# Emitting the bias, spatial-weight and depthwise-weight setup behind the first group's attention part in an eight-core encoder step

## The chip, the cores and the metric

The kernel runs on all 8 NeuronCores of one Trainium2 chip, the same program on each with its own data. The metric is the device time in microseconds of the slowest core. Each core has five instruction streams: TensorE (PE), ScalarE (ACT), VectorE (DVE), GpSimd (POOL) and SyncE (SP, which here only issues DMAs). They run in order, each by itself, and wait for each other at semaphores. POOL issues DMAs too, on a queue of its own.

## What is computed

One step of a two-layer streaming encoder. Layer 0 has differential attention (4 heads) beside a gated MLP with a causal 128 x 128 position mixing; layer 1 is a Conformer convolution of width 31. Each core takes 2 prompt sequences of 2048 frames and 1 sample stream of 16 frames. The parts of the reference for which the setup in question prepares data:

```python
bias = rel_bias[_t5_bucket(k_pos[None, :] - q_pos[:, None])]          # 32 buckets x 4 heads
s = s + jnp.transpose(bias, (2, 0, 1)).astype(jnp.float32)[None, :, None]
s = jnp.where(allowed[None, None, None], s, -jnp.inf)
p = jax.nn.softmax(s, axis=-1)
...
wm = jnp.where(causal[None], w_s, 0).astype(v.dtype)                  # 4 x 128 x 128
s = jnp.einsum('gij,bnjgc->bnigc', wm, vp) + b_s.T[None, None, :, :, None]
...
c = lax.conv_general_dilated(ctx, w_dw[:, None, :], window_strides=(1,),   # w_dw: 31 x 1024
                             padding='VALID', feature_group_count=C_WIDTH) + b_dw
```

## The kernel before

**How the order comes about.** The Python code calls `S.add(engine, fn, r=keys, w=keys)` for every instruction (L54 on). Each engine runs its instructions in the order in which they were added. `Sched` derives the waits from the keys: who reads a key waits for its last writer; who writes a key waits for its last writer and for all readers since. A key names a buffer or a part of one, and two accesses to different parts of a buffer are held apart only as far as their keys differ. A DMA also waits for the DMA sixteen before it on SP, since 16 semaphores are used in turn.

**The buffers.** `T` is a scratch of six slots of 128 x 512 float32, with keys `("T", 0)` to `("T", 5)`. The setup uses it, and so do the attention part, the gates and layer 1. `BT` holds the 12 bias blocks, `wmT` the four masked and transposed mixing matrices, `wdwT` the transposed depthwise weights, `blk31` a block constant.

**The program, in order of emission.**
1. x of the first two tiles, the identity, column vectors and broadcast rows, on SP; the lambda product on VectorE (L293 to L299).
2. The bias setup (L301 on): the table `rel_bias` and a copy of its row 15 into slot 0, a one-hot matrix into slot 1, per head a broadcast into slot 2, a matmul to `pA` or `pB`, a copy to slot 3 or 4, a DMA of 192 KB to the DRAM scratch `gd_scr`, two skewed loads back from it (`tdf`, `tpf`) into slot 5, and three VectorE instructions that write `BT` (L330 to L332). Two mask tables are loaded into slot 5 with head 0.
3. The spatial weights (L334 on): a triangle into slot 0, four loads of `w_s` into slots 1 and 2, transposes (L340), and four VectorE instructions (L341). Then the depthwise weights: two loads into slots 3 and 4, eight transposes (L348) and copies (L349), and `blk31`.
4. The weight loads on POOL's queue: 7 DMAs for `w0`, 2 for `wo0`, and 28 that convert layer 1's weights into the DRAM scratches `w1s_scr` and `wo1s_scr`.
5. `emit_A(parts)` for the two tiles of group 0, the attention part: statistics of x (ACT L393, POOL L382 and L383), the scaled copy `xs` or `qkb` (VectorE L395), transposes (L404), `xnT` (L407), projections K, V and Q (L453), stores of K and V through slots 0 and 1 (`ko`, `vo`), transposes into `qT` and `KT` (L493, L494).
6. The loop over 16 groups of two tiles: `load_group` and `prefetch_w1` on SP, then `emit_rest`: G0 (a projection of the gate), the QK and PV products of each head between the other gate steps, the output projection, then `l1_group`, into which the attention part of the next group is woven.
7. The sample stream.

QK reads all of `BT` (from item 2), the mixing step G4 reads `wmT`, and `dgbuild` of layer 1 reads `wdwT` and `blk31` (item 3). The attention part (item 5) reads none of them.

Of the kernel before, what the change touches and what calls it, by code (L numbers as in the profile page):

```python
# [13 lines left out]
ALU = mybir.AluOpType  # L14
# [133 lines left out]
def build_program(n_prompt_tiles=NTILE, do_sample=True, nseq=2):  # L148
    nc = bass.Bass("TRN2", target_bir_lowering=False)
    S = Sched()  # L150
    st = ExitStack()

    def din(name, shape, dt=F32):
        return nc.dram_tensor(name, shape, dt, kind="ExternalInput")
# [9 lines left out]
    rb_d = din("rel_bias", [32, 4])  # L164
# [9 lines left out]
    ws_d = din("w_s0", [4, 128, 128])  # L174
# [4 lines left out]
    wdw_d = din("w_dw1", [31, D])  # L179
# [22 lines left out]
    gd_d = nc.dram_tensor("gd_scr", [4, 128, 384], F32)  # L202
# [36 lines left out]
    T = sb("T", [128, 6, 512], F32)  # L239
# [7 lines left out]
    pA = ps("pA", [128, 512], F32)  # L247
    pB = ps("pB", [128, 512], F32)
# [17 lines left out]
    _skip = set(os.environ.get("KSKIP", "").split(","))  # L266
# [32 lines left out]
    S.add("dve", lambda e: e.tensor_scalar(stt[:, 5:6], stt[:, 4:5], -0.2, None, ALU.add), r=["lam3"], w=["nlam"])  # L299
    NLAM = stt[:, 5:6]  # L300

    if "bias" not in _skip:
        rbt = T[0:32, 0, 0:4]
        rb15 = T[0:32, 0, 4:8]
        rb8 = T[0:32, 0, 8:12]
        oh = T[0:32, 1, 0:384]
        lhb = T[0:32, 2, :]
# [7 lines left out]
        for h in range(4):
            pbank = pA if h % 2 == 0 else pB
            pk = "pA" if h % 2 == 0 else "pB"
            S.add("pe", lambda e, h=h, pb=pbank: e.matmul(pb[:, 0:384], lhb[:, h * 128:(h + 1) * 128], oh, start=True, stop=True), r=[("T2", h), "T1"], w=[pk])
            gsb = T[:, 3 + (h % 2), 0:384]
            gk = ("T", 3 + (h % 2))  # L320
            S.add("dve", lambda e, pb=pbank, g=gsb: e.tensor_copy(g, pb[:, 0:384]), r=[pk], w=[gk])
            dma("sp", gd_d.ap()[h], gsb, r=[gk], w=[("gd", h)])
            tdf = T[:, 5, 0:128]
            tpf = T[:, 5, 128:256]
            dma("sp", tdf, bass.AP(gd_d, h * 128 * 384 + 127, [[383, 128], [1, 128]]), r=[("gd", h)], w=["T5a"])
            dma("sp", tpf, bass.AP(gd_d, h * 128 * 384 + 255, [[383, 128], [1, 128]]), r=[("gd", h)], w=["T5b"])
            if h == 0:
                dma("sp", T[:, 5, 256:384], cmp_d.ap(), w=["T5c"])
                dma("sp", T[:, 5, 384:512], cms_d.ap(), w=["T5d"])
            S.add("dve", lambda e, h=h, a=tdf: e.tensor_tensor(BT[:, h, :], a, T[:, 5, 256:384], ALU.add), r=["T5a", "T5c"], w=[("BT", h)])  # L330
            S.add("dve", lambda e, h=h, a=tdf: e.tensor_tensor(BT[:, 8 + h, :], a, T[:, 5, 384:512], ALU.add), r=["T5a", "T5d"], w=[("BT", 8 + h)])
            S.add("dve", lambda e, h=h, a=tpf: e.tensor_copy(BT[:, 4 + h, :], a), r=["T5b"], w=[("BT", 4 + h)])  # L332

    if "ws" not in _skip:  # L334
        dma("sp", T[:, 0, 0:128], ctri_d.ap(), r=["T0a", "T0b", "T0c"], w=["T0tri"])
        for g in range(4):
            wsl = T[:, 1 + (g % 2), 0:128]
# [5 lines left out]
    if "wdw" not in _skip:
        dma("sp", T[0:31, 3, :], wdw_d.ap()[:, 0:512], r=[("T", 3)], w=[("T", 3)])
        dma("sp", T[0:31, 4, :], wdw_d.ap()[:, 512:1024], r=[("T", 4)], w=[("T", 4)])
        for c in range(8):
            src = T[0:31, 3 + c // 4, (c % 4) * 128:(c % 4 + 1) * 128]
            S.add("pe", lambda e, a=src: e.transpose(pM[:, 0:31], a, idf[0:31, 0:31]), r=[("T", 3 + c // 4), "idf"], w=["pM"])  # L348
            S.add("dve", lambda e, c=c: e.tensor_scalar(wdwT[:, c, :], pM[:, 0:31], 0.5, None, ALU.mult), r=["pM"], w=[("wdwT", c)])  # L349
        dma("sp", blk31[:, :], cblk_d.ap(), w=["blk31"])  # L350
# [697 lines left out]
```

How the kernel before makes its waits and increments, by code:

```python
        def run(ename, eng):  # L125
            waited = {}
            for op in self.ops[ename]:
                for d in sorted(op.deps, key=lambda d: d.val):
                    k = id(d.sem)
                    if waited.get(k, 0) < d.val:
                        eng.wait_ge(d.sem, d.val)
                        waited[k] = d.val
                if op.fn is None:
                    continue
                ins = op.fn(eng)
                if op.dma:
                    ins.then_inc(op.sem, 16)
                elif op.needed:
                    ins.then_inc(op.sem, 1)
```

## Time and profile before

| | us |
|---|---|
| median of 2 runs (3995.55 and 4006.83) | 4001.19 |
| the profiled execution, its own time | 4006.56 |
| its span, on the slowest core (core 3) | 4004.7 |
| spans of its other cores | 3970.8 to 3996.9 |
| busy in the span: PE / PEld | 2543.9 (64%) / 1679.5 (42%) |
| busy in the span: DVE / ACT / POOL | 1140.9 (28%) / 1105.5 (28%) / 1046.6 (26%) |
| chain that ended last: PE / ACT / issue / DVE / DMA / POOL | 48% / 13% / 12% / 11% / 8% / 5% |

The profile shows one execution on its slowest core. PEld is the load of matmul weights, which overlaps PE. The chain is followed back from the last instruction, at each step to what released it; "issue" is time in which an engine waited for nothing that the profile shows. The busy shares are averages over 4 ms and say little about a stretch at the start, so the rows below are nearly all of the first 330 us. A timeline row gives the start and the time of an instruction (or of several alike, "x8"), its engine and line, and in brackets the idle time before it and what ended it. SPq is the issue of a DMA on SP; the time in such a row is that of the issue, not of the transfer.

### The profile page before, as it was taken

What the parts mean: (1) busy time and instruction counts of PE and PEld (TensorE: products, weight loads), DVE (VectorE), ACT (ScalarE), POOL (GpSimd) and SP (SyncE); (2) the same over time, 40 slices, a digit from 0 to 9 for tenths busy, and PEclk for the clock granted to TensorE, in tenths of its full rate; (3) what the DMA queues carried; (4) which work ended last, traced back from release to release, by engine and by line L of the source; (5) the groups of instructions that cost most, each with busy time, mean ns of one, the idle gap of its engine ahead of it and who ended that gap; (6) DMA issues with size and microseconds to landing.
All of it is one profiled execution on the core that took longest, in us unless ns stands there. A gap on an engine that the chain in (4) does not pass through costs nothing.

```text
span 4004.7 us, 78403 instructions; the slowest of 8 cores (3970.8 to 4004.7 us)
## 1 busy us (share of the span) xinstructions
PE 2543.9 (64%) x30272; PEld 1679.5 (42%) x30272; DVE 1140.9 (28%) x2328; ACT 1105.5 (28%) x2457; POOL 1046.6 (26%) x1344
## 2 busy tenths in 40 slices
PE   0157676766666667676656666766776666776163
PEld 0025353535344445544434343535453444555142
DVE  0142423232322323232232323232323233222121
ACT  0022213132323324142222223232314233241131
POOL 2122323232222222222232323222222222222311
PEclk9978787878778787877878787878787787878566
DMA  9801112121112011120111111111211120111411
GB/s 130 92 37 54 64 49 69 49 69 49 69 33 74 25 58 48 49 69 33 63 48 56 53 59 44 58 61 49 69 49 69 41 77 17 55 37 61 63 37 55
DMA packets 107999, 224.01 MB, mean 56 GB/s; under 512 B 46333, under 2 KB 64413, under 8 KB 107633
## 3 DMA queue, kind: packets, MB, share of 16 engines
q1 hardware_dynamic: 58401, 196.98, 15.0%
q0 software_dynamic: 49232, 22.02, 5.1%
q8 instruction: 245, 4.01, 0.4%
q14 instruction: 121, 0.99, 0.1%
HBM read 206.18 MB, written 43.26 MB: 62 GB/s over the span
## 4 chain that ended last, share of the span: by engine, by line
PE 48%; ACT 13%; issue 12%; DVE 11%; DMA 8%; POOL 5%; SPq 1%; DVEq 1%; ACTq 1%; POOLq 0%
PE pB L750 7%; PE pS L750 6%; PE pA L453 4%; PE pB L453 4%; PE pA L723 4%; PE pS L723 4%; PE pO L599 3%; DMA wo1c<-wo1s_scr 3%; ACT PT L584 3%; PE pA L634 2%; PE pS L579 2%; ACT T L825 2%; PE pA L844 2%; PE pB L634 2%; PE pB L723 2%
## 5 line engine op out<-in xcount | busy, mean ns | idle before, releaser
L453 PE MATMUL pA<-w,xnT 128*128 128x512 bf16 x928 | 313.1, 498 | 98.8 <-DVE qkb L472 83.9
L728 POOL TENSOR_TENSOR dgc<-blk,wdwT 128x992 bf16<-128x992 f32 x136 | 265.5, 1961 | 399.7 <-PE pB L750 207.1
L453 PE MATMUL pB<-w,xnT 128*128 128x512 bf16 x920 | 306.6, 493 | 53.3 <-DVE qkb L472 48.2
L750 PE MATMUL pB<-uT,dgc 32*32 32x256 bf16 (+1 forms) x8432 | 279.9, 293 | 59.0 <-DVE PT L741 55.0
L599 PE MATMUL pO<-VA,PT 128*128 128x130 bf16 x2312 | 234.7, 265 | 78.3 <-ACT PT L584 77.7
L579 PE MATMUL pS<-qT,KT 64*128 64x128 bf16 x1562 | 202.5, 251 | 120.6 <-ACT PT L584 117.4
L750 PEld LDWEIGHTS pB<-uT,dgc 32*32 32x32 bf16 x8432 | 233.9, 102 | 101.2 <-issue 73.6
L750 PE MATMUL pS<-uT,dgc 32*32 32x256 bf16 (+1 forms) x8432 | 238.9, 265 | 37.4 <-DVE PT L741 32.5
L584 ACT ACTIVATE PT<-pS 128x512 bf16<-128x512 f32 (+3 forms) x454 | 241.3, 535 | 42.2 <-PE pS L579 11.7
L599 PEld LDWEIGHTS pO<-VA,PT 128*128 128x128 bf16 x2312 | 197.7, 122 | 123.9 <-issue 112.2
L750 PEld LDWEIGHTS pS<-uT,dgc 32*32 32x32 bf16 x8432 | 207.4, 91 | 65.3 <-issue 52.2
L453 PEld LDWEIGHTS pA<-w,xnT 128*128 128x128 bf16 x928 | 110.3, 123 | 257.3 <-issue 219.0
L382 POOL TENSOR_SCALAR stt<-stt 128x1 f32<-128x1 f32 (+1 forms) x132 | 25.4, 192 | 718.9 <-ACT xs L393 324.6
L723 PE MATMUL pS<-PT,w1c 128*128 128x256 bf16 (+1 forms) x1632 | 185.2, 270 | 39.2 <-ACT ysq L757 39.2
L723 PE MATMUL pA<-PT,w1c 128*128 128x256 bf16 (+1 forms) x1088 | 153.6, 304 | 69.7 <-ACT ysq L757 44.6
L579 PEld LDWEIGHTS pS<-qT,KT 64*128 64x128 bf16 x1562 | 117.5, 107 | 185.3 <-issue 164.1
L453 PEld LDWEIGHTS pB<-w,xnT 128*128 128x128 bf16 x920 | 106.7, 121 | 197.4 <-issue 150.5
L723 PEld LDWEIGHTS pS<-PT,w1c 128*128 128x128 bf16 x1632 | 153.4, 98 | 68.3 <-issue 51.8
L822 POOL TENSOR_TENSOR T<-T,PT 128x256 f32<-128x256 f32 (+1 forms) x136 | 108.7, 827 | 240.1 <-DVE T L819 240.1
L844 PE MATMUL pA<-wo1c,yb 128*128 128x256 bf16 x528 | 91.5, 347 | 116.7 <-POOL yb L832 38.9
L756 ACT ACTIVATE yb<-pB,cols 128x256 bf16<-128x256 f32 (+1 forms) x68 | 31.9, 469 | 461.6 <-PE pB L750 461.6
L579 PE MATMUL pM<-qT,KT 64*128 64x128 bf16 x750 | 108.9, 253 | 76.7 <-ACT PT L584 75.7
(193 smaller groups left out, 4045.5 us busy)
## 6 DMA issues: line engine op xcount, KB each, us to landing
w1c<-w1s_scr SPq DMA_DIRECT2D x136, 768.0 KB, 4.4
wo1c<-wo1s_scr SPq DMA_DIRECT2D x68, 512.0 KB, 4.6
xg<-x SPq DMA_DIRECT2D x32, 512.0 KB, 4.9
y<-T SPq DMA_DIRECT2D x32, 512.0 KB, 2.9
ko<-T SPq DMA_DIRECT2D x32, 256.0 KB, 2.1
vo<-T SPq DMA_DIRECT2D x32, 256.0 KB, 2.4
w<-w_in POOLq DMA_DIRECT2D x7, 1024.0 KB, 35.4
w1s_scr<-w_in POOLq DMA_DIRECT2D x24, 256.0 KB, 65.2
```

Source lines behind the costliest of these rows:

```text
L453: ins = e.matmul(pb[:, :], XT[:, dt, :], w0[:, dt, j * 512:(j + 1) * 512], start=(dt == 0), stop=(dt == 7))
L579: ins = e.matmul(o, KT[c * 64:(c + 1) * 64, h, j * 128:(j + 1) * 128], QT[c * 64:(c + 1) * 64, h, :], start=True, stop=(near is None))
L584: S.add("act", lambda e, g0=g0, g1=g1, psb=psb: e.activation(out=PT[:, ptb, g0 * 128:g1 * 128], in_=psb[:, 0:(g1 - g0) * 128], func=AF.Exp ...
L599: ins = e.matmul(po[:, c * 130:(c + 1) * 130], PT[:, ptb, j * 128:(j + 1) * 128], VA[:, j, h, :], start=(j == 0), stop=(j == ntk - 1))
L634: ins = e.matmul(pb[:, :], XT[:, et, :], wo0[:, et, j * 512:(j + 1) * 512], start=(et == 0), stop=(et == 7))
L723: ins = e.matmul(dst, wv[:, dt, s_, :], XN[:, dt, 0:Tn], start=(dt == 0), stop=(dt == 7))
L728: S.add("pool", lambda e: e.tensor_tensor(dgc[:, c % 2, :, :], blk31[:, :].unsqueeze(1).to_broadcast([128, 31, 32]), wdwT[:, c, :].unsquee ...
L750: ins = e.matmul(pc[32 * b:32 * b + 32, 0:Tn], dgc[32 * b:32 * b + 32, c % 2, w_, :], uT[32 * b:32 * b + 32, c, w_:w_ + Tn], start=(w_ == ...
L756: S.add("act", lambda e: e.activation(out=yb[:, c, 0:Tn], in_=pc[:, 0:Tn], func=AF.Identity, bias=cols[:, 2, c:c + 1]), r=[pck, ("cols", 2 ...
L822: S.add("pool", lambda e, t1=t1: e.tensor_tensor(t1, t1, R_, ALU.mult), r=[k1, ("PT", 0)], w=[k1])
L825: S.add("act", lambda e, c=c, t1=t1, t2=t2: e.activation(out=t2, in_=t1, func=AF.Tanh, scale=cols[:, 3, c:c + 1], bias=cols[:, 4, c:c + 1] ...
L844: ins = e.matmul(pb[:, k * 256:(k + 1) * 256], yb[:, ct, k * 128:(k + 1) * 128], wv[:, ct, :], start=(ct == 0), stop=(ct == 7))
```

## The change

The three blocks of items 2 and 3 become the body of a function `late_setup()`, which is called right behind `emit_A(parts)` of group 0 and ahead of the loop over the groups. All their instructions and DMAs stay, and in the same order among themselves. Since the block now comes behind code that uses `T`, its keys are changed: keys for parts of a slot (`"T0a"`, `"T0b"`, `"T0c"`, `"T1"`, `("T2", h)`, `"T5a"` to `"T5d"`, `"T0tri"`, `("Tws", g % 2)`) become the slot's own key. Cut to its core (the block is otherwise only indented):

```diff
-    if "bias" not in _skip:
+    def late_setup():
+        if "bias" not in _skip:
...
-        dma("sp", rbt, rb_d.ap(), w=["T0a"])
-        dma("sp", rb15, bass.AP(rb_d, 15 * 4, [[0, 32], [1, 4]]), w=["T0b"])
-        dma("sp", oh, coh_d.ap(), w=["T1"])
+            dma("sp", rbt, rb_d.ap(), w=[("T", 0)])
+            dma("sp", rb15, bass.AP(rb_d, 15 * 4, [[0, 32], [1, 4]]), w=[("T", 0)])
+            dma("sp", oh, coh_d.ap(), w=[("T", 1)])
...
-            S.add("dve", lambda e, h=h: e.tensor_copy(lhb[:, h * 128:(h + 1) * 128], rb8[:, h:h + 1].to_broadcast([32, 128])), r=["T0c"], w=[("T2", h)])
+                S.add("dve", lambda e, h=h: e.tensor_copy(lhb[:, h * 128:(h + 1) * 128], rb8[:, h:h + 1].to_broadcast([32, 128])), r=[("T", 0)], w=[("T", 2)])
...
-            dma("sp", tdf, bass.AP(gd_d, h * 128 * 384 + 127, [[383, 128], [1, 128]]), r=[("gd", h)], w=["T5a"])
-            dma("sp", tpf, bass.AP(gd_d, h * 128 * 384 + 255, [[383, 128], [1, 128]]), r=[("gd", h)], w=["T5b"])
+                dma("sp", tdf, bass.AP(gd_d, h * 128 * 384 + 127, [[383, 128], [1, 128]]), r=[("gd", h)], w=[("T", 5)])
+                dma("sp", tpf, bass.AP(gd_d, h * 128 * 384 + 255, [[383, 128], [1, 128]]), r=[("gd", h)], w=[("T", 5)])
-            if h == 0:
-                dma("sp", T[:, 5, 256:384], cmp_d.ap(), w=["T5c"])
-                dma("sp", T[:, 5, 384:512], cms_d.ap(), w=["T5d"])
+                if h == 0:
+                    dma("sp", T[:, 5, 256:384], cmp_d.ap(), w=[("T", 5)])
+                    dma("sp", T[:, 5, 384:512], cms_d.ap(), w=[("T", 5)])
...
-            wk = ("Tws", g % 2)
-            dma("sp", wsl, ws_d.ap()[g], r=["T1", ("T2", 0), ("T2", 1), ("T2", 2), ("T2", 3)], w=[wk])
+                wk = ("T", 1 + (g % 2))
+                dma("sp", wsl, ws_d.ap()[g], r=[("T", 1), ("T", 2), ("T", 2), ("T", 2), ("T", 2)], w=[wk])
...
     if groups:
         parts = make_parts(0)
         emit_A(parts)
+    late_setup()
     for gi in range(len(groups)):
```

SP's instructions of the first 45, as the difference between the two programs (`-` before, `+` after). `ko` and `vo` are the stores of K and V of the attention part of group 0:

```order
 L257 DMA T<-lambda_k 128x64
+L257 DMA ko<-T 128x512
+L257 DMA vo<-T 128x512
+L257 DMA ko<-T 128x512
+L257 DMA vo<-T 128x512
 L257 DMA T<-rel_bias 32x4 x2
 L257 DMA T<-c_oh 32x384
```

The four stores stood behind `blk<-c_blk`, the last DMA of the setup; now they stand ahead of its first.

The same queue with what each DMA waits for, head 0 of the bias setup, before (d_sp5 and so on are the semaphores of earlier DMAs of SP):

```order
L257 DMA gd_scr<-T 128x384 [waits d_sp4,s_dve]
L257 DMA T<-gd_scr 128x128 [waits d_sp5,d_sp4]
L257 DMA T<-gd_scr 128x128 [waits d_sp6]
L257 DMA T<-c_maskp 128x128 [waits d_sp7]
L257 DMA T<-c_masks 128x128 [waits d_sp8]
```

And in the changed program:

```order
L257 DMA T<-rel_bias 32x4 [waits d_sp5,d_sp3]
L257 DMA T<-rel_bias 32x4 [waits d_sp6,d_sp5]
L257 DMA T<-c_oh 32x384 [waits d_sp7,d_sp4]
L257 DMA gd_scr<-T 128x384 [waits d_sp8,s_dve]
L257 DMA T<-gd_scr 128x128 [waits d_sp9,d_sp8]
L257 DMA T<-gd_scr 128x128 [waits d_sp10,d_sp9]
L257 DMA T<-c_maskp 128x128 [waits d_sp11,d_sp10]
L257 DMA T<-c_masks 128x128 [waits d_sp12,d_sp11]
```

Each names two semaphores now. The first is that of sixteen DMAs ago; the second is that of the DMA it must follow: d_sp3 and d_sp4 belong to the `ko` and `vo` of tile 1, d_sp5 to the first `rel_bias` load, and from d_sp8 on each load into slot 5 names the DMA directly ahead of it.

VectorE, before, from the end of the lambda product (L299):

```order
L299 TENSOR_SCALAR stt<-stt 128x1
L311 TENSOR_TENSOR T<-T 32x4
L312 TENSOR_SCALAR T<-T 32x4
L314 COPY T<-T 32x128 x4
L321 COPY T<-pA 128x384
```

The changed program, same place (its lines from 312 on are one higher in the setup block and two higher behind it):

```order
L299 TENSOR_SCALAR stt<-stt 128x1
L397 TENSOR_SCALAR xs<-xg,stt 128x1024
L409 TENSOR_TENSOR xnT<-pT,cols 128x1024
L474 CAST qkb<-pA 128x512
L481 CAST VA<-pB 128x4x128
L495 COPY qT<-pT 128x512
L496 COPY KT<-pT 128x4x128
```

Behind these and the same six of tile 1 stands the setup's L312, which was L311. TensorE's order is turned in the same way: both tiles' transposes and projections, then the setup's 4 matmuls and 12 transposes, then G0's projection.

## Rows read from the trace of the kernel before

**Rows 1.** The page, busy tenths in 40 slices of 100 us, PE and DMA

```profile
PE   0157676766666667676656666766776666776163
...
DMA  9801112121112011120111111111211120111411
```

**Rows 2.** Windows of core 3 at the start; columns in the first line

```profile
core 3: us, PE busy (x) PEld busy (x) DVE busy (x) ACT busy (x) POOL busy (x), PEclk, DMA share, GB/s
...
135.00:166.00 31.00, 1.61 (x2) 0.50 (x2) 1.91 (x7) 0.00 (x0) 0.33 (x1) 1.00 1.19 125
166.00:175.00 9.00, 0.00 (x0) 0.00 (x0) 0.56 (x1) 0.00 (x0) 0.00 (x0) 1.00 0.51 87
175.00:195.00 20.00, 4.04 (x12) 2.14 (x12) 4.63 (x20) 0.00 (x0) 0.00 (x0) 1.00 0.14 40
```

**Rows 3.** Timeline: start us, us, engine, line, operation; the setup and POOL's statistics

```profile
109.07 0.15 DVE L311 TENSOR_TENSOR T<-T 32x4 f32<-32x4 f32 x1
...
134.76 0.57 POOL L383 TENSOR_TENSOR stt<-stt,nhalf 128x1 f32<-128x1 f32 x1
...
175.32 0.29 DVE L330 TENSOR_TENSOR BT<-T 128x128 bf16<-128x128 f32 x1 [8.55 <-DMA T<-gd_scr]
...
178.41 0.80 SPq L257 DMA_DIRECT2D T<-gd_scr  x2
...
180.34 0.29 DVE L330 TENSOR_TENSOR BT<-T 128x128 bf16<-128x128 f32 x1 [3.92 <-DMA T<-gd_scr]
```

**Rows 4.** The chain that ended last, in order of time: start us, us, what

```profile
94.12 14.85 DMA T<-rel_bias
...
112.42 12.84 DMA gd_scr<-T
...
158.43 7.03 DMA T<-gd_scr
...
166.85 4.92 DMA gd_scr<-T
...
171.84 3.39 DMA T<-gd_scr
...
176.49 1.86 DMA gd_scr<-T
...
178.89 0.32 SPq L257
...
180.19 2.24 DMA T<-w_s
...
184.75 4.22 DMA T<-w_dw
```

**Rows 5.** Timeline: end of the setup, attention part of group 0, G0

```profile
194.87 0.75 DVE L395 TENSOR_SCALAR xs<-xg,stt 128x1024 bf16<-128x1024 f32 x1
...
198.26 3.38 PE L453 MATMUL pA<-w,xnT 128*128 128x512 bf16 x8 [1.48 <-DVE xnT L407]
...
202.40 0.37 SPq L257 DMA_DIRECT2D ko<-T  x1
...
216.90 0.33 SPq L257 DMA_DIRECT2D ko<-T  x1
...
222.07 1.89 PE L453 MATMUL pA<-w,xnT 128*128 128x512 bf16 x8
...
222.68 0.41 DVE L494 COPY KT<-pT 128x512 bf16<-128x512 bf16 x1
```

**Rows 6.** DMA issues of the first 330 us: count, KB each, median us to landing

```profile
w<-w_in POOLq DMA_DIRECT2D x7, 1024.0 KB, 35.4
...
gd_scr<-T SPq DMA_DIRECT2D x4, 192.0 KB, 8.8
...
ko<-T SPq DMA_DIRECT2D x2, 256.0 KB, 2.0
```

**Rows 7.** Readers of w1c up to 330 us: ns min/median/max, first and last start

```profile
L723 PE MATMUL pA<-PT,w1c x32: 269/321/418, 305.9 to 319.9; 128*128 128x256 bf16 x32
```

More of the change, by code:

```diff
@@ L300, in build_program @@
     NLAM = stt[:, 5:6]
-    if "bias" not in _skip:
[L303 to L307, printed above, removed]
-        dma("sp", rbt, rb_d.ap(), w=["T0a"])
-        dma("sp", rb15, bass.AP(rb_d, 15 * 4, [[0, 32], [1, 4]]), w=["T0b"])
-        dma("sp", oh, coh_d.ap(), w=["T1"])
-        S.add("dve", lambda e: e.tensor_tensor(rb8, rbt, rb15, ALU.subtract), r=["T0a", "T0b"], w=["T0c"])
-        S.add("dve", lambda e: e.tensor_scalar(rb8, rb8, 8.0, None, ALU.mult), r=["T0c"], w=["T0c"])
-        for h in range(4):
-            S.add("dve", lambda e, h=h: e.tensor_copy(lhb[:, h * 128:(h + 1) * 128], rb8[:, h:h + 1].to_broadcast([32, 128])), r=["T0c"], w=[("T2", h)])
[L315 to L324, printed above, removed]
-            dma("sp", tdf, bass.AP(gd_d, h * 128 * 384 + 127, [[383, 128], [1, 128]]), r=[("gd", h)], w=["T5a"])
-            dma("sp", tpf, bass.AP(gd_d, h * 128 * 384 + 255, [[383, 128], [1, 128]]), r=[("gd", h)], w=["T5b"])
-            if h == 0:
-                dma("sp", T[:, 5, 256:384], cmp_d.ap(), w=["T5c"])
-                dma("sp", T[:, 5, 384:512], cms_d.ap(), w=["T5d"])
-            S.add("dve", lambda e, h=h, a=tdf: e.tensor_tensor(BT[:, h, :], a, T[:, 5, 256:384], ALU.add), r=["T5a", "T5c"], w=[("BT", h)])
-            S.add("dve", lambda e, h=h, a=tdf: e.tensor_tensor(BT[:, 8 + h, :], a, T[:, 5, 384:512], ALU.add), r=["T5a", "T5d"], w=[("BT", 8 + h)])
-            S.add("dve", lambda e, h=h, a=tpf: e.tensor_copy(BT[:, 4 + h, :], a), r=["T5b"], w=[("BT", 4 + h)])
@@ L334, in build_program @@
[L334 to L337, printed above, removed]
-            wk = ("Tws", g % 2)
-            dma("sp", wsl, ws_d.ap()[g], r=["T1", ("T2", 0), ("T2", 1), ("T2", 2), ("T2", 3)], w=[wk])
-            S.add("pe", lambda e, a=wsl: e.transpose(pM[:, 0:128], a, idf[:, :]), r=[wk, "idf"], w=["pM"])
-            S.add("dve", lambda e, g=g: e.scalar_tensor_tensor(wmT[:, g, :], pM[:, 0:128], 0.25, T[:, 0, 0:128], ALU.mult, ALU.mult), r=["pM", "T0tri"], w=[("wmT", g)])
@@ L343, in build_program @@
[L343 to L350, printed above, removed]
+    def late_setup():
+        if "bias" not in _skip:
+            rbt = T[0:32, 0, 0:4]
+            rb15 = T[0:32, 0, 4:8]
+            rb8 = T[0:32, 0, 8:12]
+            oh = T[0:32, 1, 0:384]
+            lhb = T[0:32, 2, :]
+            dma("sp", rbt, rb_d.ap(), w=[("T", 0)])
+            dma("sp", rb15, bass.AP(rb_d, 15 * 4, [[0, 32], [1, 4]]), w=[("T", 0)])
+            dma("sp", oh, coh_d.ap(), w=[("T", 1)])
+            S.add("dve", lambda e: e.tensor_tensor(rb8, rbt, rb15, ALU.subtract), r=[("T", 0), ("T", 0)], w=[("T", 0)])
+            S.add("dve", lambda e: e.tensor_scalar(rb8, rb8, 8.0, None, ALU.mult), r=[("T", 0)], w=[("T", 0)])
+            for h in range(4):
+                S.add("dve", lambda e, h=h: e.tensor_copy(lhb[:, h * 128:(h + 1) * 128], rb8[:, h:h + 1].to_broadcast([32, 128])), r=[("T", 0)], w=[("T", 2)])
+            for h in range(4):
+                pbank = pA if h % 2 == 0 else pB
+                pk = "pA" if h % 2 == 0 else "pB"
+                S.add("pe", lambda e, h=h, pb=pbank: e.matmul(pb[:, 0:384], lhb[:, h * 128:(h + 1) * 128], oh, start=True, stop=True), r=[("T", 2), ("T", 1)], w=[pk])
+                gsb = T[:, 3 + (h % 2), 0:384]
+                gk = ("T", 3 + (h % 2))
+                S.add("dve", lambda e, pb=pbank, g=gsb: e.tensor_copy(g, pb[:, 0:384]), r=[pk], w=[gk])
+                dma("sp", gd_d.ap()[h], gsb, r=[gk], w=[("gd", h)])
+                tdf = T[:, 5, 0:128]
+                tpf = T[:, 5, 128:256]
+                dma("sp", tdf, bass.AP(gd_d, h * 128 * 384 + 127, [[383, 128], [1, 128]]), r=[("gd", h)], w=[("T", 5)])
[3 more added lines that the diff above has]
+                    dma("sp", T[:, 5, 384:512], cms_d.ap(), w=[("T", 5)])
+                S.add("dve", lambda e, h=h, a=tdf: e.tensor_tensor(BT[:, h, :], a, T[:, 5, 256:384], ALU.add), r=[("T", 5), ("T", 5)], w=[("BT", h)])
+                S.add("dve", lambda e, h=h, a=tdf: e.tensor_tensor(BT[:, 8 + h, :], a, T[:, 5, 384:512], ALU.add), r=[("T", 5), ("T", 5)], w=[("BT", 8 + h)])
+                S.add("dve", lambda e, h=h, a=tpf: e.tensor_copy(BT[:, 4 + h, :], a), r=[("T", 5)], w=[("BT", 4 + h)])
+        if "ws" not in _skip:
+            dma("sp", T[:, 0, 0:128], ctri_d.ap(), r=[("T", 0), ("T", 0), ("T", 0)], w=[("T", 0)])
+            for g in range(4):
+                wsl = T[:, 1 + (g % 2), 0:128]
+                wk = ("T", 1 + (g % 2))
+                dma("sp", wsl, ws_d.ap()[g], r=[("T", 1), ("T", 2), ("T", 2), ("T", 2), ("T", 2)], w=[wk])
+                S.add("pe", lambda e, a=wsl: e.transpose(pM[:, 0:128], a, idf[:, :]), r=[wk, "idf"], w=["pM"])
+                S.add("dve", lambda e, g=g: e.scalar_tensor_tensor(wmT[:, g, :], pM[:, 0:128], 0.25, T[:, 0, 0:128], ALU.mult, ALU.mult), r=["pM", ("T", 0)], w=[("wmT", g)])
+        if "wdw" not in _skip:
+            dma("sp", T[0:31, 3, :], wdw_d.ap()[:, 0:512], r=[("T", 3)], w=[("T", 3)])
+            dma("sp", T[0:31, 4, :], wdw_d.ap()[:, 512:1024], r=[("T", 4)], w=[("T", 4)])
+            for c in range(8):
+                src = T[0:31, 3 + c // 4, (c % 4) * 128:(c % 4 + 1) * 128]
+                S.add("pe", lambda e, a=src: e.transpose(pM[:, 0:31], a, idf[0:31, 0:31]), r=[("T", 3 + c // 4), "idf"], w=["pM"])
+                S.add("dve", lambda e, c=c: e.tensor_scalar(wdwT[:, c, :], pM[:, 0:31], 0.5, None, ALU.mult), r=["pM"], w=[("wdwT", c)])
+            dma("sp", blk31[:, :], cblk_d.ap(), w=["blk31"])
```

## The prediction, made before the changed kernel ran

> **What bounds the kernel now.** I read the page's slices first, then the start, because every edit lies there. In the slices [rows 1] the reader is to see that TensorE works from the second slice to the last and that only the first, some 100 us, is empty on it while the DMA engines are full. Those 100 us are the loading of the weights: seven w DMAs, then wo, w1s_scr and wo1s_scr, all on POOL's queue [rows 6]. The windows [rows 2] show when it ends on core 3: the DMA share is 1.19 from 135 to 166 us, 0.51 from 166 to 175, and 0.14 after that.
>
> The chain of waits [rows 4] says what TensorE waits for in that time. It is not the weights: w lands a median 35.4 us after issue [rows 6], so the first projections could run by then. It is the setup chain: small DMAs on SP's queue, each waiting for the one before, at a price that the weight traffic sets. The same kind of round trip, 192 KB from T to gd_scr, takes 12.84 us at 112 us, 4.92 at 167 us and 1.86 at 176 us; a table of half a KB (rel_bias) takes 14.85 us at 94 us. The timeline [rows 3, 5] puts the ends of that chain: its first VectorE instruction (L311) at 109.07, and the first of the attention part (L395, xs) right behind its last, at 194.87. The projection of G0, the first instruction of the rest of group 0, starts at 222.07.
>
> From there on nothing is tied to the clock on the wall except data that has long landed, so what the start of G0 moves by, the end moves by. The sum is therefore made for that start.
>
> **What the change does to it, part 1: the attention part moves up.** It needs rstd of tile 0, which POOL writes only after it has issued its last weight DMA: L383 starts at 134.76 and takes 0.57 [rows 3], so it is there at 135.3. POOL's order is not changed. So xs can run at 135.4 instead of 194.87, 59.5 us earlier. All that follows in the part moves with it: ko of tile 1 from 216.90 to 157.4, the last KT copy from 222.68 (0.41 us) to an end at 163.6 [rows 5]. One price changes: the stores ko and vo of tile 0 now meet the full DMA engines, and tile 1 may overwrite T0 and T1 only when they have landed. For 256 KB I scale the loaded 12.84 us for 192 KB to 17 us: issued at 142.9 (202.40 less 59.5, the store follows K's copy of tile 0), landed at 160, wanted at 156.7. So ko of tile 1 goes out between 157.4 and 160.6; I take 160.6. The traffic of that time hardly changes: four stores of 256 KB come in, gd_scr twice at 192 KB and the small tables go out, a few hundred KB at 125 GB/s [rows 2, 6], under 3 us.
>
> **Part 2: when the setup chain can start.** Its first DMA (rel_bias) now writes T0, whose last reader is the ko of tile 1, and the second writes the same key, so it waits for the first. That is three landings one after the other. Issued at 160.6, ko takes about the 7.03 us of the DMA that was issued at 158.43 and so lands at 167.6; rel_bias at that time 4.92, the second 3.39 [rows 4]. VectorE's first instruction of the chain comes at t0 = 160.6 + 7.0 + 4.9 + 3.4 = 175.9. Call it t0.
>
> **Part 3: how long the chain then is.** The engines are empty behind t0, so each landing has its unloaded price: gd_scr 1.86; T from gd_scr 1.93 (issue at 178.41, L330 at 180.34), taken as 2.0; a 64 KB table 2.24; w_dw 4.22 [rows 3, 4].
> - From L311 to the issue of gd_scr it was 112.42 - 109.07 = 3.35 us; the first matmul now waits for all four copies into T2 instead of one (+0.35): 3.7.
> - Head 0: 1.86, then four loads into T5. They had keys of their own and flew together; now all four write one key and so go one by one: 2.0 + 2.0 + 2.24 + 2.24. VectorE's three BT writes and the copy to the next issue are 176.49 - 175.32 = 1.17. Sum 11.5.
> - Heads 1 and 2: 1.86 + 2.0 + 2.0 + 1.17 = 7.0 each. Head 3: 1.86 + 4.0 = 5.9 to its last landing.
> - w_s: the first load is issued 1.3 us after that head's last load (178.89, the second of the pair, to 180.19) and lands 1.5 us after it; the others go one by one now, so the fourth is issued two landings later, 4.5; w_dw 0.4 later and 4.22 long. Sum 10.6.
> - the eight transposes with their copies: from the landing at 184.75 + 4.22 = 188.97 to 194.87, 5.9.
>
> Together 3.7 + 11.5 + 14.0 + 5.9 + 10.6 + 5.9 = 51.6 us. The same chain took 194.87 - 109.07 = 85.8 us before. The one-by-one loads cost some 10 us of the 51.6; the emptier DMA engines give 44.
>
> **Part 4: the sum.** G0 can start at 175.9 + 51.6 = 227.5, against 222.07: +5.4 us. Its eight matmuls ran right behind others at 1.89 us; now they come after tens of us with only tiny matmuls, as the first projection did at 198.26 with 3.38 us [rows 5]: +1.5. Behind SP's chain stand xg of group 1 and the two w1c loads; w1c is read first at 305.9 [rows 7], 80 us later, so their delay costs nothing, and would only cost if it passed 75 us. The order of everything after G0 is unchanged, 0 us. Sum: **+6.9 us**. Against the profiled execution's own 4006.56 us that is 4013.5. That execution is 5.4 us above the median of the runs shown, so the forecast is 4001.2 + 6.9 = **4008 us**.
>
> What was bought is that 27 us of the attention part lie beside the weight traffic; what is paid is that 52 us of round trips lie behind it, where nothing else can run. Before, the round trips lay under the traffic for 57 us and only their tail of some 29 us and the attention part of 27 us lay bare.
>
> **The rivals.**
> - *The landings are quick (12 in 100).* If small transfers pass the weight traffic, ko lands 2.0 us after 157.4 and both rel_bias loads 1.86 each; t0 is then VectorE's own 163.6, G0 starts at 215.2, +1.5 for the slow matmuls: -5.4 us, 3996. Against it: 12.84 and 14.85 us in rows 4 for small transfers under the same load; for it: on core 3 the load is ending just then. The Trainium skill (DMA: Bandwidth & Descriptors, Queues, rings and completion order) says that each DMA engine takes turns between the queues that it has work for, packet by packet, which would let SP's transfers through this quickly. By that rule the time is this rival's; the trace does not bear it out, since half a KB took 14.85 us.
> - *The first landings pay the full load (16 in 100).* The stores come late or the weights last longer: 160.6 + 17 + 14.85 + 14.85 = 207.3 for t0, +38 us, 4040, at the far end; one such landing instead of three is +17 us, 4018. For it: the share is still 1.19 up to 166 us.
> - *Slower by over 2% (1 in 100).* The chain has about 20 landings in series. Each at the loaded 12.84 instead of about 2 costs 10.8 us more; from the eighth on the loss is over 80 us, which needs the load to go on to 260 us, 4090 or more. Only if some queue held weights that long; by rows 2 it is down to 0.14 behind 175 us, and w1c's landing in the rest is not in the chain.
> - *It does nothing (7 in 100).* A wait further on that hangs on a fixed time takes up the shift: 4001. I find none: the weights have landed.
> - *Faster by over 2% (1 in 100).* That takes 80 us, more than the whole empty stretch behind 135 us that could be saved; listed for completeness.
>
> **How the numbers follow.** The forecast's own case has 63 in 100. Two percent is about what a measurement of this kernel can tell from no change, 80 us; the largest effect that I can build from rows is 38. So: faster 0.01, same 0.98, slower 0.01. The runs of before lie 11 us apart, 5.6 on either side. The range reaches down to the quick landings less that, 3996 - 6 = 3990, and up into the second rival, 24 us past the median plus that, 4031; what is left out is its far end and both large cases.
>
> **What would show it.** In the changed profile: xs at 135 to 136 us with POOL's L383 just before it (part 1); ko of tile 1 issued at 157 to 161; the first rel_bias issued only after it landed, and VectorE's subtraction at 172 to 180 (part 2); four landings in a row for head 0, two for each other head, each of about 2 us (part 3); G0's projection at 225 to 232 with matmuls of the slow kind (part 4); w1c landed long before its first reader. Wrong: G0 before 216 (the quick rival) or after 240 (the loaded one), or a G0 that is late while the end is not.

## The result, and the profile after

| | median us | ratio to the kernel before, 95% interval |
|---|---|---|
| before (39 runs) | 4002.09 | |
| changed (40 runs) | 4016.87 | 1.0033 (1.0021 to 1.0045), +13 us (8 to 18) |

The ratio compares undisturbed runs, in which no die showed a lower clock. The change is a small loss: 13 us where +6.9 was forecast, and a median of 4016.87 where 4008 was. The profiled execution took 4013.73 us; its slowest core is again core 3, with a span of 4011.9.

The timeline of the changed kernel on core 3 (start us, us, engine, line, operation), the places that answer to [rows 3, 5]:

```profile
142.51 0.57 POOL L385 TENSOR_TENSOR stt<-stt,nhalf 128x1 f32<-128x1 f32 x1
143.19 0.75 DVE L397 TENSOR_SCALAR xs<-xg,stt 128x1024 bf16<-128x1024 f32 x1 [31.58 <-POOL stt L385]
...
179.09 0.15 DVE L312 TENSOR_TENSOR T<-T 32x4 f32<-32x4 f32 x1 [7.16 <-DMA T<-rel_bias]
...
231.09 3.59 PE L455 MATMUL pA<-w,xnT 128*128 128x512 bf16 x8
231.26 0.19 DVE L350 TENSOR_SCALAR wdwT<-pM 128x31 f32<-128x31 f32 x1 [0.53 <-PE pM L349]
```

The reader is to see the attention part behind POOL's statistic, then 52 us of setup, and G0 behind its last transpose at 231.09 with the slow matmuls (3.59 us for eight). The chain that ended last, same kernel and core (start us, us, what), shows what the 52 us are made of:

```profile
165.81 5.12 DMA ko<-T
171.00 4.20 DMA T<-rel_bias
175.27 3.73 DMA T<-rel_bias
...
183.39 1.89 DMA gd_scr<-T
185.36 1.84 DMA T<-gd_scr
187.26 1.87 DMA T<-gd_scr
189.21 1.93 DMA T<-c_maskp
191.21 1.92 DMA T<-c_masks
...
221.32 7.13 DMA T<-w_dw
```

There are three landings before the first arithmetic; then a store and four loads for head 0 follow one by one, at 1.8 to 1.9 us each. The windows of core 3 (columns as in [rows 2]) give the reason for the price: the DMA engines are nearly idle while this goes on.

```profile
135.00:166.00 31.00, 14.41 (x59) 6.23 (x60) 6.17 (x9) 3.54 (x6) 3.99 (x7) 0.85 1.12 120
166.00:175.00 9.00, 4.17 (x22) 1.80 (x20) 2.06 (x4) 1.20 (x2) 0.00 (x0) 0.88 0.46 99
175.00:195.00 20.00, 4.72 (x7) 2.27 (x8) 2.82 (x11) 0.00 (x0) 0.00 (x0) 0.50 0.11 28
```

**One milestone for all kernels.** Spans of single executions differ by some 10 us from core to core, so beside the timed ratio I use the start of the first layer-1 projection, the first reader of w1c, as a mean over the 8 cores of the profiled execution. Up to there lies all that the edits touch. On core 3 of before and after:

```profile
L723 PE MATMUL pA<-PT,w1c x64: 269/273/418, 305.9 to 356.0; 128*128 128x256 bf16 x64
```

```profile
L725 PE MATMUL pA<-PT,w1c x64: 269/273/417, 319.3 to 369.5; 128*128 128x256 bf16 x64
```

The mean is 300.9 us before (294.2 to 305.9) and 310.9 after (302.0 to 319.3): **+10.0 us**. From there to the end it is 3684.6 us before and 3684.7 after, as means of the cores, so these two profiles show nothing behind the milestone.

The experiments ran in three later sets, on three different chips (e1, e2, e3 and e5; e4, e6, e8 and e9; e10 and the second e8), and the kernel before was profiled only once, ahead of them. So a milestone against 300.9 compares two sets, and the chip may differ. In e1, e2 and e3 POOL's first statistic comes at 123.1, 124.8 and 123.4 us as means of the cores, against 129.7 before and 129.9 in the changed kernel. Where the attention part stands first and waits for that statistic, as in e1 and e3, the milestone therefore probably looks some 6 us better than the edit makes it.

### The profile page after: what moved, and what is told of

Read it like the earlier page. It is cut to its first block, busy times and chain, and to the rows that moved or that the text cites. A ratio compares the mean times of both kernels' runs of the same rounds, so it can differ in the third digit from the quotient of the medians.

```text
span 4011.9 us, 78405 instructions; the slowest of 8 cores (3963.0 to 4011.9 us)
## 1 busy us (share of the span) xinstructions
PE 2542.8 (63%) x30272; PEld 1681.0 (42%) x30272; DVE 1143.0 (28%) x2328; ACT 1104.0 (28%) x2457; POOL 1046.8 (26%) x1344
## 4 chain that ended last, share of the span: by engine, by line
PE 47%; issue 15%; ACT 13%; DVE 11%; DMA 6%; POOL 6%; DVEq 1%; ACTq 1%; SPq 0%; POOLq 0%
PE pB L752 7%; PE pS L752 6%; PE pA L455 4%; PE pA L725 4%; PE pB L455 4%; PE pS L725 3%; PE pO L601 3%; DMA wo1c<-wo1s_scr 3%; ACT PT L586 2%; PE pA L636 2%; PE pA L846 2%; PE pS L581 2%; ACT T L827 2%; PE pB L636 2%; PE pB L725 2%
## 5 line engine op out<-in xcount | busy, mean ns | idle before, releaser
L752 PEld LDWEIGHTS pS<-uT,dgc 32*32 32x32 bf16 x8432 | 207.3, 91 | 64.8 <-issue 51.6
```

What stands on the lines that cost most here:

```text
L752: ins = e.matmul(pc[32 * b:32 * b + 32, 0:Tn], dgc[32 * b:32 * b + 32, c % 2, w_, :], uT[32 * b:32 * b + 32, c, w_:w_ + Tn], start=(w_ == ...
```

## The experiments

All kernels below but e3 compute the whole step; the ratio is the number to read, since each kernel was compared with the kernel before on its own chip. The last column is that ratio in us.

| kernel | what | first w1c reader, mean of 8 cores | ratio to before (95%) | in us |
|---|---|---|---|---|
| changed | late, coarse keys | 310.9 (+10.0) | 1.0033 (1.0021 to 1.0045) | +13 |
| e1 | late, fine keys | 292.1 (-8.8) | 0.9984 (0.9963 to 1.0004) | -6 |
| e2 | early, coarse keys | 312.6 (+11.7) | 1.0031 (0.9996 to 1.0065) | +12 |
| e3 | no chain | 236.7 (-64.2) | 0.9834 (0.9796 to 0.9872) | -66 |
| e5 | before, conversions spread | 243.7 (-57.2) | 0.9888 (0.9855 to 0.9922) | -45 |
| e4 | before, conversions in one piece behind A | 278.5 (-22.4) | 0.9972 (0.9938 to 1.0005) | -11 |
| e6 | late, fine keys, spread | 250.7 (-50.2) | 0.9853 (0.9763 to 0.9942) | -59 |
| e8 | side by side, spread | 219.8 (-81.1) | 0.9800 (0.9734 to 0.9867) | -80 |
| e8 again | | 219.4 (-81.5) | 0.9811 (0.9795 to 0.9828) | -75 |
| e9 | e8, loads first on SP | 224.5 (-76.4) | 0.9794 (0.9741 to 0.9847) | -82 |
| e10 | e9, VectorE's order too | 214.9 (-86.0) | 0.9811 (0.9795 to 0.9828) | -75 |

### The two halves of the edit: place and keys

**e1, the place alone.** `late_setup` with the old keys:

```diff
-            dma("sp", rbt, rb_d.ap(), w=[("T", 0)])
-            dma("sp", rb15, bass.AP(rb_d, 15 * 4, [[0, 32], [1, 4]]), w=[("T", 0)])
-            dma("sp", oh, coh_d.ap(), w=[("T", 1)])
+            dma("sp", rbt, rb_d.ap(), w=["T0a", ("T", 0)])
+            dma("sp", rb15, bass.AP(rb_d, 15 * 4, [[0, 32], [1, 4]]), w=["T0b"])
+            dma("sp", oh, coh_d.ap(), w=["T1", ("T", 1)])
```

The other keys for parts of a slot ("T0c", ("T2", h), "T5a" to "T5d", "T0tri", ("Tws", g % 2)) are as before the change.

> The setup stands behind the attention part, as in the change, but with the keys for parts of the slots that the kernel before had (the first load into slot 0 and the one-hot load also carry the slot's key, so that they wait for the stores ko and vo). The loads for one head fly together again. Unloaded a landing in series costs 1.9 us: four tpf loads, two mask tables and the second rel_bias load (3.7) come to about 15 us less than in the changed kernel. My theory (the loss is made of round trips in series behind the weight traffic): G0 starts about 15 us earlier than in the changed kernel, total near 4002 - 2 = 4000 us, ratio to before 0.999 to 1.001. Rival (the place costs, not the keys: the chain behind the attention part is as long as before): 4010 or more, ratio 1.002 or more. Rival (the loss lies later in the program, in the clock): 4014, like the changed kernel.

Measured: 3994.4 us, ratio 0.9984 (0.9963 to 1.0004), which the first theory gave (0.999 to 1.001, 15 us below the changed kernel). The chain of core 3 has one landing less for each pair:

```profile
147.13 9.89 DMA ko<-T
157.54 4.76 DMA T<-rel_bias
...
165.81 1.89 DMA gd_scr<-T
169.16 2.11 DMA T<-c_masks
...
191.75 8.40 DMA T<-w_dw
```

From the setup's first VectorE instruction to its last it is 43.1 us as a mean of the cores, against 52.3 in the changed kernel, and from the first rel_bias issue to that instruction 5.3 against 8.9: by these two stretches the keys cost 12.8 us here. The timed ratios put it at 19 us (+13 against -6) and the milestones at 18.8, of which some 6 are probably the set's, by POOL's statistic; the interval of e1 alone is wide enough for 12.8. So the move by itself is no loss; it may be a small gain, which these runs do not separate from none.

**e2, the keys alone.** The call is put back ahead of the weight loads:

```diff
-    late_setup()
     for gi in range(len(groups)):
...
+    late_setup()
     if "weights" not in _skip:
```

> The setup stands where it stood before the change, but with the coarse keys of the change: only the second half of the edit. The extra landings in series (second rel_bias load, tpf, two mask tables of head 0) now fall under the weight traffic, at 10 to 13 us each, until that traffic ends near 166 us; what is left runs at 2 us each. My theory: the setup ends 12 to 16 us later than before (near 209 us on core 3), G0 likewise, total near 4016. Rival (under the weight traffic the keys are free, since the chain waits for the traffic anyway): within 4 us of before, 4002 to 4006. Rival (every extra landing pays the loaded price to the end): 7 landings, +60 us or more, 4060.

Measured: 4016.03 us, ratio 1.0031, the milestone +11.7: as much as the whole change, and just below the first theory's 12 to 16 us. The interval of the timed ratio just reaches no change, so it is the milestone that speaks against "free", and POOL was through with the weight issues earlier in e2 than before (its statistic at 124.8 against 129.7), not later. The chain of its slowest core, core 1:

```profile
87.27 15.47 DMA T<-rel_bias
...
117.09 10.65 DMA gd_scr<-T
127.81 14.67 DMA T<-gd_scr
142.56 12.27 DMA T<-gd_scr
154.90 4.92 DMA T<-c_maskp
159.89 4.70 DMA T<-c_masks
```

Head 0's loads now follow each other at 14.67 and 12.27 us. As means of the cores, the first VectorE instruction of the setup comes 7.8 us later than before (105.6 against 97.8, behind the second rel_bias load), and from there to the last it takes 2.8 us more. The timed results of the four kernels are 0 us (early, fine keys), -6 (late, fine), +12 (early, coarse) and +13 (late, coarse). The keys are the loss, at either place.

### What the start is worth

**e3, no chain.** BT, wmT and wdwT are filled with constants by VectorE and only the block constant is loaded; bias, masks and both weight tables are left out.

```diff
-    if "bias" not in _skip:
...
+    S.add("dve", lambda e: e.memset(BT[:, :, :], 0.0), w=[("BT", k) for k in range(12)])
+    S.add("dve", lambda e: e.memset(wmT[:, :, :], 0.01), w=[("wmT", g) for g in range(4)])
+    S.add("dve", lambda e: e.memset(wdwT[:, :, :], 0.1), w=[("wdwT", c) for c in range(8)])
+    dma("sp", blk31[:, :], cblk_d.ap(), w=["blk31"])
```

> The setup chain is left out: the bias blocks, the mixing matrices and the depthwise weights are filled with constants by VectorE, only the block constant is loaded; so no bias and no masks act on the scores. The attention part starts when POOL has written rstd, near 135 us, and G0 follows it at 27 us. My theory (what G0 moves by, the end moves by): G0 near 163 us instead of 222, total 4002 - 59 = 3943, ratio 0.985. Rival (a later wait takes the shift up, w1c's conversion or the stores): less than half of it, 3975 or more.

Measured: ratio 0.9834 (0.9796 to 0.9872), -66 us, milestone -64.2, of which some 6 us are probably the set's. What the start moves by, the end moves by within the noise, and no later wait takes up half of it. So the setup chain is worth some 60 us of this kernel. With it gone the attention part waits for POOL's statistic alone, as in the changed kernel, beside the weight traffic:

```profile
128.42 0.57 POOL L338 TENSOR_TENSOR stt<-stt,nhalf 128x1 f32<-128x1 f32 x1
129.09 0.75 DVE L350 TENSOR_SCALAR xs<-xg,stt 128x1024 bf16<-128x1024 f32 x1 [27.09 <-POOL stt L338]
...
132.55 3.57 PE L408 MATMUL pA<-w,xnT 128*128 128x512 bf16 x8 [1.55 <-DVE xnT L362]
```

### What sets the price of a round trip

**e5, the kernel before with the 28 conversions spread.** They are put in a list and issued one by one between the attention steps of group 0; the first w1c loads stand behind them.

```diff
             for n, f in enumerate(H):
                 f()
+                if convs:
+                    convs.pop(0)()
...
-        prefetch_w1()
+        if gi:
+            prefetch_w1()
         sl_ = slots_of(gi)
         pend = emit_rest(parts, after_first_O=lambda: l1_norm_a(sl_[0], 0))
+        if not gi:
+            while convs:
+                convs.pop(0)()
+            prefetch_w1()
```

> The kernel before (setup ahead, fine keys), but the 28 DMAs that convert layer 1's weights are no longer issued ahead of everything: they stand one by one between the attention steps of group 0 on POOL's queue, and the first w1c loads behind them. If the weight traffic sets the price of the setup's round trips, then with about 9 MB of w and wo ahead of it instead of all of it the DMA engines are free near 80 us, POOL's rstd is there by then too, the bias chain of head 0 to 3 runs at 2 us a landing, the setup ends near 120 to 125 and G0 starts near 150: about -70 us from there. The 28 conversions then compete with group 0 and the first w1c loads may wait for them: up to 20 us back. Total 3935 to 3955. Rival (the chain's price is SP's own, not the traffic's): G0 stays near 222, total 4002 or more.

Measured: 3946.63 us, ratio 0.9888, milestone -57.2, inside what the first theory gave. The end moved by 45 us (31 to 58) and so perhaps by less than the milestone. The setup itself is unchanged, but from its first VectorE instruction to its last it takes 39 us as a mean of the cores, where it took 93 before. Windows and chain of core 3:

```profile
80.00:120.00 40.00, 7.57 (x12) 3.00 (x12) 8.21 (x32) 2.52 (x4) 0.82 (x2) 1.00 0.19 52
```

```profile
89.85 1.89 DMA gd_scr<-T
...
96.19 1.88 DMA gd_scr<-T
98.14 1.91 DMA T<-gd_scr
```

The DMA share is 0.19, where it was 1.08 in the same window of the kernel before and 1.19 later on [rows 2], and the 192 KB store lands in 1.89 us where it took 12.84 [rows 4]. That shows the cause: the price of a round trip was the traffic's.

**e4, the conversions in one piece behind the attention part.**

```diff
-    if "w1s" not in _skip:
-        convert_l1_weights()
...
         emit_A(parts)
+    convert_l1_weights()
     for gi in range(len(groups)):
```

> The kernel before, but the 28 DMAs that convert layer 1's weights are issued in one piece behind the attention part of group 0 instead of ahead of it. Both kernels that hold the conversions back have the light start: setup over near 124 us, G0 near 151. Theory: POOL can issue the 28 only as fast as the engines take them (in the kernel before it stood in these issues until 134 us), so here POOL is held for 50 to 80 us in group 0 while the gates wait for its products; of the 57 us that the spread version has won by the first layer-1 projection, half or more is lost: 3975 to 4000. Rival (issuing costs POOL only its 0.83 us each, 23 us in all): like the spread version, 3945 to 3960.

Measured: 3979.57 us, ratio 0.9972 (0.9938 to 1.0005), milestone -22.4, as the first theory had it. Core 5, the slowest, shows POOL held in the issues for 66 us:

```profile
139.94 14.28 POOL L257 DMA_DIRECT2D w1s_scr<-w_in  x16
...
205.64 0.83 POOL L257 DMA_DIRECT2D wo1s_scr<-w_out  x1 [0.64 <-issue]
206.55 0.62 POOL L426 TENSOR_SCALAR T<-T 128x512 f32<-128x512 f32 x1
...
208.67 0.63 ACT L431 ACTIVATE T<-T 128x512 f32<-128x512 f32 x1 [45.76 <-POOL T L427]
```

ScalarE waits 45.76 us for the gate's product. From G0's gate activation to the milestone it takes 123 us as a mean of the cores, and 91 in e5. Where the issues stand on POOL decides as much as when the bytes move.

**e6, the move of the change in the light start**: e1 and e5 together, so that against e5 only the place differs.

```diff
         emit_A(parts)
+    late_setup()
     for gi in range(len(groups)):
```

> The spread version with the move of the change and fine keys: the attention part of group 0 first, the setup behind it, and no conversion traffic beside either. If the order matters only through the weight traffic, then both orders are the same sum of a 27 us attention part and a chain of some 40 us: within 8 us of the spread version with the setup first (3946.6), 3940 to 3955. If the place itself costs something (cold matmuls, queues), 3960 or more.

Measured: ratio 0.9853, with a wide interval (0.9763 to 0.9942), so I go by the milestone: 250.7 against e5's 243.7, 7.0 us later. That is one profile each, on two chips, and the timed ratios do not separate the two kernels. Taken as it is, the late place costs 7 us without the traffic, inside the 8 us that the first theory allowed. My reading is that part of it is the landings between the attention part and the chain, and part the slow matmuls of G0 (its gate's activation comes 3.5 us after the setup's last copy); no run takes them apart. So the order matters mainly through the traffic.

### Round trips side by side

**e8.** The four heads go through four banks and places of their own in w1c, free until the first prefetch; the tables are loaded at once, the 12 transposes done in two batches. Its core:

```diff
+        bk = [(pA, "pA"), (pB, "pB"), (pS[0], "pS0"), (pS[1], "pS1")]
...
+        for h in range(4):
+            pb, pk = bk[h]
+            gsb = W0[:, h * 384:(h + 1) * 384]
+            S.add("dve", lambda e, pb=pb, g=gsb: e.tensor_copy(g, pb[:, 0:384]), r=[pk] + W1R, w=[("gs", h)])
+            dma("sp", gd_d.ap()[h], gsb, r=[("gs", h)] + W1R, w=[("gd", h)])
+        for h in range(4):
+            dma("sp", W1[:, h * 256:h * 256 + 128], bass.AP(gd_d, h * 128 * 384 + 127, [[383, 128], [1, 128]]), r=[("gd", h)] + W1R, w=[("td", h)])
+            dma("sp", W1[:, h * 256 + 128:h * 256 + 256], bass.AP(gd_d, h * 128 * 384 + 255, [[383, 128], [1, 128]]), r=[("gd", h)] + W1R, w=[("tp", h)])
```

> The spread version with the setup written so that its round trips lie side by side: the four heads' matmuls go to four banks, their copies and loads to places of their own in w1c (unused until the first prefetch), all loads of tables are issued at once, the 12 transposes are done in two batches. The chain from the first VectorE instruction to the last, 38 to 40 us in the spread version, becomes 3.5 + about 4 (gd_scr) + about 5 (eight loads issued one behind the other) + 3 = 15 to 18 us. If the start of G0 still carries one to one: 20 to 24 us less than 3946.6, 3920 to 3930. Rival (the DMA issues on SP, 0.3 us each and up to 2 us under traffic, eat it up): less than 8 us gained.

Measured: ratio 0.9800, and 0.9811 (0.9795 to 0.9828) in the second set; 3918.14 us in that, where 3920 to 3930 was expected. The milestone is 23.9 us ahead of e5's. From the first VectorE instruction to xs it is 14 us on core 3 (expected: 15 to 18):

```profile
85.02 0.15 DVE L327 TENSOR_TENSOR T<-T 32x4 f32<-32x4 f32 x1
...
88.35 4.22 SPq L257 DMA_DIRECT2D gd_scr<-w1c  x4
...
92.72 4.61 SPq L257 DMA_DIRECT2D w1c<-gd_scr  x8
...
99.24 0.75 DVE L418 TENSOR_SCALAR xs<-xg,stt 128x1024 bf16<-128x1024 f32 x1
```

> The version with the setup side by side once more, unchanged, for a closer number: ratio to before 0.980, 3921 us.

**e9, the table and lambda loads at the head of SP's queue**, each lambda load with a key of its own.

```diff
+    setup_loads()
+    for k, t in enumerate([lq1_d, lk1_d, lq2_d, lk2_d]):
+        dma("sp", lamt[:, k, :], bcast_rows(t, 64), w=[("lam", k)])
     for k, t in enumerate([g0_d, g1_d, bdw_d, lng_d, lnb_d]):
...
-    for k, t in enumerate([lq1_d, lk1_d, lq2_d, lk2_d]):
-        dma("sp", lamt[:, k, :], bcast_rows(t, 64), w=[("T", 4)])
```

> As the version with the setup side by side, and the table loads and the four lambda loads stand at the head of SP's queue, the lambda loads without waiting for each other. In the spread version the setup's first VectorE instruction came at 82 to 88 us, behind the lambda loads in series under the traffic of w. Now it should come near 55 to 65, bound by the column vectors (49 us in the kernel before) and VectorE's order. Then POOL's rstd (83 to 90 us, behind the exponential of lambda on ScalarE) comes earlier too. Expected another 15 to 25 us: 3897 to 3912. Rival (the w traffic itself, over near 75 us, holds every round trip until then): 5 us or less.

A miss: 3917.82 us, and the milestone is 4.7 us later than e8's. VectorE's order had a wait of its own, for the column vectors that the new loads had pushed back in SP's queue (core 7):

```profile
76.29 0.17 DVE L350 COPY cols<-cols 128x16 f32<-128x16 f32 x1 [67.28 <-DMA cols<-conv_ln_b]
...
85.14 0.14 DVE L302 TENSOR_TENSOR T<-T 32x4 f32<-32x4 f32 x1
```

**e10** puts VectorE's instructions on those vectors behind the setup.

```diff
-    S.add("dve", lambda e: e.tensor_copy(cols[:, 5:7, :], cols[:, 3:5, :]), r=[("cols", 3), ("cols", 4)], w=[("cols", 5), ("cols", 6)])
...
     setup_front()
     setup_back()
+    S.add("dve", lambda e: e.tensor_copy(cols[:, 5:7, :], cols[:, 3:5, :]), r=[("cols", 3), ("cols", 4)], w=[("cols", 5), ("cols", 6)])
```

The same for the two instructions behind it and those on bsT and subgb.

> The version with the loads at the head of SP's queue put the setup's first VectorE instruction at 85 to 94 us, no earlier than without that move: VectorE stood behind the column vectors' last landing (76 us) and the row load subgb (82 us), which had moved back in SP's queue. Here VectorE's instructions on those vectors stand behind the setup. If that wait in VectorE's order was the cause, the lambda product and the setup's front run at 40 to 55 us, its round trips lie under the w traffic at about 13 us each but side by side, and the scaled copy xs comes when subgb has landed, near 82 to 85 instead of 99 to 108: G0 and the end 15 to 22 us earlier, 3895 to 3903. Rival (the setup's chain pays under the w traffic what it gained in start): within 5 us of 3918.

Half a miss: 3913.07 us, milestone 4.9 us before e8's, xs at 90 to 97 us and not at 82 to 85. The front did move to 45 to 52 us, but its stores stood behind the column vectors in SP's queue, whose issues hold SP for 7.8 to 11.9 us each under the traffic. On core 0 the first copy was ready at 57.2 and its store was issued at 79.45:

```profile
38.96 11.89 SPq L260 DMA_DIRECT2D cols<-b_dw  x1
...
56.60 0.56 DVE L313 COPY w1c<-pS 128x384 f32<-128x384 f32 x1 [0.72 <-PE pS L309]
...
60.68 7.80 SPq L260 DMA_DIRECT2D cols<-conv_ln_b  x1
...
79.45 3.58 SPq L257 DMA_DIRECT2D gd_scr<-w1c  x4
```

By time e8 and e10 are the same. Either beats the kernel before by 75 us (1.9%), and the changed kernel by more.

## Why the prediction was right, and where it was off

- **The bound** (setup chain under the weight traffic, the end follows the start): shown by e3 and e5. -64.2 us at the milestone went with -66 at the end; a lighter start cut the same chain from 93 to 39 us.
- **Part 1, the attention part 59.5 us earlier.** As a mean of the cores xs stood at 190.7 and came at 130.6, 60.1 earlier. On core 3 alone POOL was 7.8 us later than in the profile before (142.51 against 134.76 [rows 3]), although its order is the same: that is one execution against another, since four other cores were earlier. The store of tile 0 was forecast to hold tile 1 up by up to 3 us; on core 3 it did not (ko went out at 165.81, 22.6 us behind xs, where it had been 22.0). The store of tile 0 took 12.3 us there, and 9.8 to 15.3 by core, where 17 had been scaled up.
- **Part 2, three landings before the chain.** 5.12 + 4.20 + 3.73 = 13.1 us; forecast 7.0 + 4.9 + 3.4 = 15.3. From xs to the first VectorE instruction it was 35.9 us on core 3, forecast 40.5; as a mean of the cores it was 41.5. The core with the latest start met the least traffic: ko of tile 1 took 5.1 us on it, and 9.3 as a mean (up to 13.3), where 7.0 was forecast.
- **Part 3, the chain, forecast 51.6 us.** 52.2 on core 3, 52.3 as a mean. The single prices were 1.7 to 2.0 us (one of 3.30) where 1.86 to 2.24 were taken. The 7.13 us of w_dw in the chain above is no mis-sized term, although it stands against a 4.22 of [rows 4]: w_dw is loaded in two halves. The 4.22 is the first half's. In the changed kernel that one was issued at 220.85 and its first transpose ran at 225.52, 4.67 us later (4.36 before). The 7.13 is the second half's, and four transposes ran meanwhile:

```profile
228.70 0.28 PE L349 MATMUL pM<-idf,T 31*128 31x31 f32 x1 [0.72 <-DMA T<-w_dw]
```

TensorE waited 0.72 us for it, where the others wait 0.45 for VectorE, so it cost 0.3 us. It is late in e1 too (8.40 in the chain, a wait of 0.88). The x loads and the w1c loads are issued 0.8 us behind it in the changed kernel; that they share the engines is the likely reason, and no run takes them away.
- **"The one-by-one loads cost some 10 us":** 12.8 by the stretches of e1, and up to 19 by its timed ratio.
- **Part 4.** G0's gate activation came 8.5 us later as a mean of the cores (219.5 to 228.0), against a forecast of 6.9 with the slow matmuls in it. Most of the difference comes from the parts ahead: 1.0 from part 2 and 0.7 from part 3, less 0.6 from part 1. Then there is a term that was set at 0: from there to the first layer-1 projection it takes 1.5 us more as a mean (-0.1 to 3.3 by core). On core 3 one sees it in the windows from G0 to that projection, before and after:

```profile
222.00:306.00 84.00, 45.09 (x214) 20.21 (x212) 38.23 (x80) 18.07 (x52) 30.79 (x37) 0.70 0.08 31
```

```profile
231.00:319.40 88.40, 48.94 (x210) 21.30 (x211) 37.66 (x79) 17.75 (x52) 30.78 (x37) 0.69 0.00 2
```

TensorE is busy 48.94 us instead of 45.09 with the same work. The mean granted clock hardly differs (0.70 and 0.69), but more of the matmuls fell into its slow stretches, at 1.2 GHz. A projection behind G0 shows it, before and after: 1.89 us at a granted clock of 1.00, and 3.44 us at 0.52.

```profile
254.60 1.89 PE L453 MATMUL pB<-w,xnT 128*128 128x512 bf16 x8 [1.71 <-DVE gates L423]
```

```profile
266.00 3.44 PE L455 MATMUL pB<-w,xnT 128*128 128x512 bf16 x8 [2.41 <-DVE gates L425]
```

It is not shown to be a price of the late place: with the setup early, e2 takes 1.0 us more than before in this stretch (81.1 to 84.9 by core, where all cores of the kernel before lie from 81.1 to 81.9). That makes the 10.0 at the milestone. The timed +13 has an interval from 8 to 18, so 10 is in it and 6.9 is just below it. Whether the other 3 us are real stays open; the two profiles show none of it behind the milestone. So the mechanism is the one that was forecast, and what was off is size: 1.6 us up to G0's gate, mostly in parts 2 and 3, and 1.5 us behind it that part 4 had set at nothing. The forecast of part 3 was close partly by luck of single terms: the way to the first gd_scr took 4.30 us, not 3.7, and head 0 took 11.0, not 11.5.

- **The rivals.** Quick landings: out, a rel_bias load took 4.20 us and ko 5.12 on core 3, 9.89 in e1. The rule behind that rival (the Trainium skill, DMA: Bandwidth & Descriptors, Queues, rings and completion order: each DMA engine takes turns between queues packet by packet) would have small transfers pass; in e2 half a KB took 15.47 us under the traffic, so in this kernel a turn is not a quick pass. Full load on the first landings: out on core 3, where the traffic had ebbed. On four of the other cores ko of tile 1 did pay it, 11.2 to 13.3 us, but the two rel_bias loads behind it took 8.5 to 10.4 us together and not 30, and those cores had started earlier. More than 2% slower, or nothing: out.
- What the prediction left out is a comparison: it named the keys as 10 us and did not work out what the move is worth without them. By its own numbers, 6.9 less 10, that is a gain of 3 us. e1 gives -6 (-15 to +2) and e2 +12: the keys are what made the change a loss, and whether the move alone gains is open.

## What to carry to other kernels

A chain of small DMAs that each wait for the one before is priced by what else the engines carry: here 11 to 15 us a landing under bulk weight loads, 2 us without. First lower the traffic beside it (loads not needed soon go later, and in small pieces, where the issuing engine does other work), then lay its round trips side by side; moving it behind other work gave 6 us at best, against 45 for the first of these and 75 for both. When code moves to a place where its buffers are shared, give it keys as fine as it had, and let only the first access of each slot carry the slot's key: here the coarse keys cost 12 us or more at either place.

## What was not expected

- The coarse keys cost about the same at both places: 12.8 us in the quiet time (e1 against the changed kernel, by its stretches) and 11.7 under the traffic (e2), although single landings there took 11 to 15 us. My reading is that a delay under the traffic counts only by the work that it pushes past the traffic's end, and that work then runs at 2 us a landing.
- POOL is held by issues when many conversions stand together (66 us for 28 of them in e4, although one issue takes 0.83 us), and not when they stand one by one between other work (e5).
- The issue of a DMA of column vectors (128 x 8 single words) can hold SP for 8 to 12 us under the traffic (7.80 and 11.89 us in e10), and everything behind it in that queue waits: moving loads ahead of them only moved the wait (e9).
